# The spatial bias matmul over 128 rows, 126 of them zero, in place of 2 rows

**Trace summary.** How to read it: one execution, slowest core, us unless ns; L and a number is a source line. 1 busy time by engine, 2 the same in 40 slices (tenths; PEclk the granted TensorE clock), 3 DMA queues, 4 the chain that set the end, 5 groups by cost and what they waited for, 6 DMA issues and landing times.

```text
span 3260.5 us, 50561 instructions; the slowest of 8 cores (3250.2 to 3260.5 us)
## 1 busy us (share of the span) xinstructions
PE 3083.2 (95%) x16384; PEld 1489.9 (46%) x16384; DVE 1810.7 (56%) x3654; ACT 1015.7 (31%) x1584; POOL 577.3 (18%) x868
## 2 busy tenths in 40 slices
PE   3888999999999999999999999999999999999997
PEld 1343444444444444444444444444444444444453
DVE  3155465564647546465564646556475464646645
ACT  1222333323333332332323323332333323323331
POOL 1012022130201202012130211303012130211302
PEclk9989999999999999999999999999999999999999
DMA  7998444544435444444544445444354544445433
GB/s 178 213 226 224 169 149 155 188 170 157 163 141 188 174 166 161 154 165 155 188 168 148 171 142 189 169 156 175 139 180 155 176 168 160 156 152 184 166 117 120
DMA packets 98752, 544.46 MB, mean 167 GB/s; under 512 B 11074, under 2 KB 19266, under 8 KB 46148
## 3 DMA queue, kind: packets, MB, share of 16 engines
q1 hardware_dynamic: 76324, 477.74, 41.2%
q0 software_dynamic: 22176, 63.48, 9.0%
HBM read 512.37 MB, written 58.72 MB: 175 GB/s over the span
## 4 chain that ended last, share of the span: by engine, by line
PE 75%; DVE 9%; issue 6%; DMA 6%; POOL 3%; ACT 1%; DVEq 0%; SPq 0%; POOLq 0%; ACTq 0%
PE bank L343 39%; PE bank L335 15%; PE bank L414 6%; PE bank L437 5%; PE bank L349 3%; DMA ring<-wall 2%; DVE Hp L677 2%; DMA Xr<-x 2%; POOL Xr L934 1%; DVE Fp L673 1%; PE bank L479 1%; PE bank L477 1%; DVE F L824 1%; DVE Fp L674 1%; DMA Fp<-x 1%
## 5 line engine op out<-in xcount | busy, mean ns | idle before, releaser
L335 PE MATMUL bank<-ring,hT 128*128 128x512 bf16 x4096 | 929.0, 388 | 31.5 <-DVE Fp L674 23.7
L343 PE MATMUL bank<-hT,ring 128*128 128x512 bf16 x4096 | 899.8, 380 | 7.8 <-DMA ring<-wall 7.8
L335 PEld LDWEIGHTS bank<-ring,hT 128*128 128x128 bf16 x4096 | 405.2, 100 | 546.2 <-issue 99.2
L343 PEld LDWEIGHTS bank<-hT,ring 128*128 128x128 bf16 x4096 | 398.6, 98 | 479.7 <-issue 12.7
L542 ACT ACTIVATE junk<-Xr 128x1024 bf16<-128x1024 f32 x128 | 134.9, 1054 | 581.7 <-DVE Xr L804 499.3
L973 POOL TENSOR_TENSOR st_rs<-st_rs,mh 128x4 f32<-128x4 f32 x64 | 64.8, 1012 | 1267.9 <-DVE st_rs L747 1267.9
L717 DVE TENSOR_TENSOR Bp<-bank,cpk 128x512 bf16<-128x512 f32 x64 | 42.4, 683 | 432.4 <-PE bank L359 432.4
L343 PE MATMUL bank<-retT,ring 128*128 128x512 bf16 x1024 | 237.5, 380 | 21.9 <-ACT retT L579 21.9
L414 PE MATMUL bank<-ring,mergedT 128*128 128x512 bf16 x1024 | 231.8, 382 | 22.2 <-DVE mergedT L796 16.2
L437 PE MATMUL bank<-ring,h1T 128*128 128x512 bf16 x1024 | 243.3, 381 | 0.0
L343 PE MATMUL bank<-gu,ring 128*128 128x512 bf16 x1024 | 238.4, 381 | 2.4 <-DMA ring<-wall 2.4
(11 more groups left out here) (85 smaller groups left out, 3403.2 us busy)
## 6 DMA issues: line engine op xcount, KB each, us to landing
ring<-wsc SPq DMA_DIRECT2D x360, 1024.0 KB, 6.3
Fp<-x SPq DMA_DIRECT2D x64, 512.0 KB, 11.9
Xr<-x SPq DMA_DIRECT2D x64, 512.0 KB, 9.2
out<-Xr POOLq DMA_DIRECT2D x64, 512.0 KB, 5.0
ring<-wall POOLq DMA_DIRECT2D x24, 1024.0 KB, 19.5
wsc<-ring SPq DMA_DIRECT2D x24, 1024.0 KB, 17.8
cs<-cstab SPq DMA_DIRECT2D x16, 384.0 KB, 9.2
pb<-p POOLq DMA_DIRECT2D x64, 64.0 KB, 3.8
```

The costliest lines, as they stand in the source:

```text
L335: ins = h.matmul(o, lhsT=hv[:, kt, chunk(c)], rhs=w[:, kt, :], start=(kt == 0), stop=(kt == 7))
L343: ins = h.matmul(o, lhsT=w[:, kt, chunk(m)], rhs=src[:, kt, :], start=(kt == 0), stop=(kt == 7))
```

**Timings so far.**

| | before |
|---|---|
| median of 3 runs (lowest to highest) | 3263.52 us (3260.94 to 3263.58) |
| profiled execution: its own time | 3262.07 us |
| its span on the slowest core | 3260.5 us (the 8 cores: 3250.2 to 3260.5) |
| TensorE matmul busy | 3083.2 us, 95% of the span |
| VectorE / ScalarE / GpSimd busy | 56% / 31% / 18% |
| TensorE share of the chain that ended last | 75% |
| mean granted TensorE clock | 0.980 to 0.982 of full speed |

**Computes.**

```python
def spatial_gating(u, v, ws, bs):
    '''u, v: (B,S,SGU_WIDTH); ws: (G,C,C); bs: (G,C).'''
    b, s, _ = u.shape
    n = s // CHUNK                                   # CHUNK = 128
    v = unit_norm(v, GN_EPS).reshape(b, n, CHUNK, SGU_GROUPS, SGU_GROUP_DIM)
    ws_causal = ws * jnp.tril(jnp.ones((CHUNK, CHUNK), ws.dtype))[None]
    mixed = jnp.einsum('gij,bnjgd->bnigd', ws_causal, v) + bs.T[None, None, :, :, None]
    return u * mixed.reshape(b, s, SGU_WIDTH)

def reference(...):                                  # cut to the branch that the change touches
    h = rms_norm(x, g_mixer[i])
    proj = jnp.einsum('bsd,de->bse', h, w_in[i])
    q, k, v, ret_gate, su, sv, sgu_gate, merge_ret, merge_sgu = jnp.split(proj, split_at, axis=-1)
    ...                                              # retention branch: ret
    sgu = spatial_gating(gelu(su), gelu(sv), sgu_ws[i], sgu_bs[i]) * silu(sgu_gate)
    merged = sigmoid(merge_ret) * (ret @ w_ret_out[i]) + sigmoid(merge_sgu) * (sgu @ w_sgu_out[i])
    x = x + merged @ w_out[i]
    ...                                              # gated per-layer embedding, final norm
```

**Change tried.** The two operands of the bias matmul get 128 partitions in place of 2. The stationary one is ones in all of them. The moving one is set to zero in all partitions once, at the start, by GpSimd, and then partitions 0 and 1 are written by VectorE as before, behind a wait for that. The matmul, which runs once in each of the 128 mix groups, contracts over all 128 rows. Its columns, its order and the four matmuls behind it are as they were.

```diff
-        ones2 = sb("ones2", [2, 128], BF16)
-        browr = sb("browr", [2, 4, 512], BF16)
+        ones2 = sb("ones128", [128, 128], BF16)
+        browr = sb("browr", [128, 4, 512], BF16)
...
                 for dt in range(8):
                     g = dt // 2
                     o = claim("mix", s, dt)
-                    h.matmul(o, lhsT=ones2[0:2, :], rhs=browr[0:2, g, :], start=True, stop=False)
+                    h.matmul(o, lhsT=ones2[:], rhs=browr[:, g, :], start=True, stop=False)
                     for c in range(NCH):
                         ins = h.matmul(o[:, chunk(c)], lhsT=vbuf[:, c, chunk(dt)], rhs=wsT[:, chunk(g)], start=False,
                                        stop=(c == NCH - 1))
...
-            br4 = browr[:].rearrange("p g (r i) -> p g r i", r=4, i=128)
+            br4 = browr[0:2].rearrange("p g (r i) -> p g r i", r=4, i=128)
             h.wait_ge(const_dve, 4)
+
+            h.wait_ge(const_pool, 3)
             h.tensor_copy(out=br4, in_=v3(lo2f, 4, 128).unsqueeze(2).to_broadcast([2, 4, 4, 128])).then_inc(const_dve, 1)
...
             h.dma_start(out=wpp[:], in_=wpp_d[:, :, :]).then_inc(wpp_in, 16)
+            h.memset(browr[:], 0.0).then_inc(const_pool, 1)
             h.wait_ge(const_pool, 2)
```

**After the run.** Run time went down by 1.1%.

The kernel with the bias matmul over 128 rows takes 3226.03 us in its profiled execution and 3225.38 us in another, against a median of 3262.23 us before (four executions, 3260.91 to 3263.58 us). The ratio is 0.9888, with a 95% interval of 0.9864 to 0.9912: 1.1% faster, 36 us.

What follows compares the result with a forecast made beforehand. The prediction took TensorE to bound the kernel nearly everywhere: about 26 us of its work saved, all but about 2 us becoming waits for VectorE, giving 3261.5 us, 8 times in 10 between 3256 and 3266.

Steps and rivals of the forecast that it cites:

- what the change does to a group: Mix stage: a group would go from 0.65 us to 0.217 + 4 x 0.059 = 0.45 us on TensorE.
- the change between a 2-row and a 128-row matmul: Each mix group: going between the two heights was taken to cost the missing 0.2 us, which the change would remove.
- VectorE takes nearly all of it back: Mix stages: VectorE frees the qt banks at its own pace, so a stage gains only 0.1 to 0.2 us.
- The 26 us that the 128 groups save: All mix groups: 128 x 0.2 = about 26 us of TensorE work removed, mostly turning into waits for VectorE.
- the 2 us that the prediction left for the end: Whole kernel: 0.1 to 0.2 us gained per stage, in 16 stages about 2 us.
- its faster rival: Mix stages: VectorE's hold is looser, full 26 us come through, about 3237 us; faster by over 0.2% had chance 0.12.
- the stage it took as typical: Last mix stage: group 7 at most 0.24 us earlier, first v group at most 0.20 us earlier.
- something that new waits might cost: Mix stages: slower only if new waits in the stage cost clock; slower had chance 0.03.
- what the two-row matmuls cost: Mix stages: counted only as TensorE queue time, 0.2 us a group, about 26 us over 128 groups.

**Why the prediction was wrong.**

The prediction was next to no change, 3261.5 us between 3256 and 3266. The kernel took 3226 us, 1.1% less than before. The step that failed is the clock of the kernel before: the prediction had no term for it, and it was worth 35 of the 36 us.

**The main cause.** With two rows in the bias matmul, the granted clock of TensorE fell from 2.4 to 1.2 GHz at almost every mix stage, for 3.4 or 6.8 us; with 128 rows it fell at none. A fall of 3.4 us makes the super-tile about 1.6 us longer (195.4 against 193.8 us), one of 6.8 us about 3.2 us longer (197.0). The 14 falls of the profiled core from the second super-tile on come to 35.2 us, and the two kernels differ by 35.3 us there and by 36.0 us in the whole span. The rows alone are enough: with 32 or 64 rows in place of 2, and the same columns, order, group spacing (0.65 us) and wait of the weight load (0.23 us), no mix stage from the second super-tile on had a fall, and super-tiles lay 193.8 us apart where the kernel with 128 rows has 193.7 or 193.8.

**Right: what the change does to a group.** The prediction read from the spacing that a mix group (a bias matmul and four mixing matmuls) would go from 0.65 to 0.45 us; it went to 0.44. It laid the 0.2 us to the change between a 2-row and a 128-row matmul. With the bias matmuls of two groups put together, so that there are half as many changes, the loss came once for two groups (1.09 us for a pair against 1.30, and 0.88 at full height). The Trainium skill says in "TensorEngine Tiling (Array Packing)", section "Key Properties", that changing the tiling mode drains TensorE. This trace agrees as far as the wait goes: 0.23 us, in which the next weight load stands idle until the two-row matmul has streamed. No run here shows that a plain matmul over two rows is another tiling mode.

**Right: VectorE takes nearly all of it back.** The 26 us that the 128 groups save were to become waits for VectorE, which at that point still works through the four q/k transposes and so frees the PSUM banks of mix groups 4 to 7 late. The kernel after has these waits, 18.2 us in 32 of them, two in each stage, and the last mix stage took 6.92 us with its transposes, against 6.96. (The 18.2 us count from the modelled ends of the matmuls; by the starts, the two waits hold a stage up by about 1.5 us, 23 us in all.) With the bias matmul left out altogether, 1.7 us less work in a stage, super-tiles without a fall still lay 193.7 us apart. Even the 2 us that the prediction left for the end are hardly there, and its faster rival, that VectorE's hold is looser and the 26 us come through (3237 us), is not what happened: the gain came by another road.

**Wrong: the stage it took as typical.** The prediction worked its sum out in the last mix stage. On the profiled core that was the only one of the 15 after the first super-tile without a fall. The others could be seen: the page gives a mean clock of 0.980, and in the stage of super-tile 2 the same matmul goes from 0.38 to 0.60 us and the groups from 0.65 to 1.08 us, with no wait beside them. The trace's record of the clock has 75 us at half speed at the mix stages from the second super-tile on, so that up to half of it, 37 us, could be won by keeping the clock. The prediction put this term at nothing; it named the clock only as something that new waits might cost.

**Wrong: what the two-row matmuls cost.** The prediction counted them only as time in TensorE's queue. TensorE showed no idle time in the stage before, 6.80 us busy of 6.80 while the clock was at 1.2 GHz, so nothing seemed to be missing. After, it waited over 1 us in each stage and kept 2.4 GHz. (The busy time counts each matmul to its modelled end. By the starts about 0.2 us of each group of 0.65 pass without columns, but they do so with 32 and 64 rows too, where the clock holds.) The two-row matmuls did not hold up the clock though they kept the engine busy. Two runs show it from both sides. With the bias matmuls taken out, the clock still fell in 10 to 14 of 15 stages: whether TensorE idled for that time or streamed two rows, it lost the clock (41 to 61 us at half clock on a core, against 65 to 75). With all two-row matmuls left and a 128-row matmul of 512 columns added to each group, the clock never fell in a mix stage from the second super-tile on, and most super-tiles lay 195.5 us apart: 1.7 us above the 193.8 of the kernel before without a fall, which are the added 8 x 0.217 us. The Trainium skill says in "TensorE: Matmul & The Clock Gate", section "What's actually happening", that a monitor sets the clock by how busy the PE has been recently. The runs here narrow this: busy as the profile counts it is not enough, since the stage of before showed no idle time and its clock fell.

**What stays open.** With the two-row matmuls in pairs (both bias matmuls of two groups, then their eight mixing matmuls) there were 5 to 7 falls on a core instead of 13 or 14, at the same numbers of columns. Work over full height is then distributed differently within the stage, which may be why; it was not tested. Nor was the part that the 32 transposes just ahead of the stage play, which are the same in every kernel here, or why a stage falls for 3.4 us, for 6.8 or not at all. It is not known either where between 2 and 32 rows the clock begins to hold, or whether 32 rows count because of their number or because of the part of the array that they switch on.

**What to carry to other kernels.**

Look at the granted clock stage by stage, in several repeats of the loop, before a sum is worked out in one of them: here a duration that jumped from 0.38 to 0.60 us without a wait was a clock that fell, and it went on costing in the stage behind. Where TensorE runs small-contraction matmuls in a stage that another engine paces, padding the contraction with zero rows can keep the clock up, and it cost no time here (a group became shorter, 0.44 us against 0.65); it was worth 36 us although at full clock the stage became only 0.04 us shorter. Freeing work on TensorE in such a stage can do the opposite: with the bias matmul left out the kernel was slower (3246.8 to 3265.3 us) than with it over 128 rows (3225.4 and 3226.0 us).

**What the runs showed of the hardware.**

- With eight bias matmuls over 2 rows in a mix stage, TensorE's granted clock fell from 2.4 to 1.2 GHz in 13 or 14 of 15 stages of a core; over 32, 64 or 128 rows, at the same columns, in none.
- Zeros are enough for that: the added rows (30, 62 or 126) are zeros against ones. Other values were not tried.
- A weight load for 128 rows did not overlap a matmul over 2, 32 or 64 rows ahead of it (0.23 us idle each, 33.1, 29.0 and 29.3 us for 128 groups, the first with the half-clock stretches in it); behind a matmul over 128 rows it did (groups 0.44 us apart). From one 2-row matmul to the next the load did not wait (0.11 us for two loads).
